# Forget heads: no term of the query in the scores, probabilities left unscaled, and a row of reciprocals through memory that multiplies the output

**Trace summary.** How to read it: one execution, slowest core, us unless ns; L and a number is a source line. 1 busy time by engine, 2 the same in 40 slices (tenths; PEclk the granted TensorE clock), 3 DMA queues, 4 the chain that set the end, 5 groups by cost and what they waited for, 6 DMA issues and landing times.

```text
span 1598.9 us, 21955 instructions
## 1 busy us (share of the span) xinstructions
PE 1578.9 (99%) x7856; PEld 1319.3 (83%) x7856; DVE 1109.2 (69%) x1805; ACT 734.8 (46%) x1270; POOL 170.4 (11%) x190
## 2 busy tenths in 40 slices
PE   9999999999999999999999999999999999999998
PEld 7888888888888888888878888887879888888887
DVE  7676998887688766655775889998667543444446
ACT  5536976765442322323552654446434432332234
POOL 0121300000400000000007950000000000000000
PEclk9999999999999999999999999999999999999999
DMA  5566612214545656443232222121432333233233
GB/s 174 182 177 176 152 49 60 67 54 139 230 135 181 210 176 217 172 140 98 79 119 92 80 73 53 60 67 54 141 96 67 106 99 98 92 101 96 92 101 110
DMA packets 50402, 186.44 MB, mean 117 GB/s; under 512 B 7096, under 2 KB 8888, under 8 KB 47888
## 3 DMA queue, kind: packets, MB, share of 16 engines
q1 hardware_dynamic: 39024, 135.96, 26.5%
q0 software_dynamic: 10608, 48.60, 9.7%
q10 hardware_dynamic: 688, 0.79, 0.1%
HBM read 175.83 MB, written 6.87 MB: 114 GB/s over the span
## 4 chain that ended last, share of the span: by engine, by line
PE 87%; DVE 8%; ACT 2%; issue 2%; DMA 1%; SPq 0%; DVEq 0%; ACTq 0%
PE ps L2318 19%; PE ps L2320 18%; PE ps L2319 18%; PE ps L2401 2%; PE ps L2403 2%; PE ps L2402 2%; PE ps L2601 2%; PE ps L2603 1%; PE ps L2602 1%; PE ps L2874 1%; PE ps L2875 1%; PE ps L2873 1%; PE ps L2560 1%; PE ps L2931 1%; DVE w_lo L1339 1%
## 5 line engine op out<-in xcount | busy, mean ns | idle before, releaser
L2318 PE MATMUL ps<-h_hi,w_hi 128*128 128x512 f32 x832 | 326.8, 393 | 1.2 <-DVE h_lo L1959 0.8
L2320 PE MATMUL ps<-h_hi,w_lo 128*128 128x512 f32 x832 | 324.0, 389 | 0.0
L2319 PE MATMUL ps<-h_lo,w_hi 128*128 128x512 f32 x832 | 323.8, 389 | 0.0
L1339 DVE TENSOR_TENSOR w_lo<-raw,w_hi 128x1024 fp32r<-128x1024 f32 x178 | 221.1, 1243 | 74.2 <-ACT w_hi L705 62.0
L638 ACT ACTIVATE w_hi<-raw 128x1024 fp32r<-128x1024 f32 x125 | 131.4, 1052 | 166.5 <-DMA raw<-in_panels 166.5
L2318 PEld LDWEIGHTS ps<-h_hi,w_hi 128*128 128x128 f32 x832 | 156.2, 188 | 36.9 <-issue 2.5
L2320 PEld LDWEIGHTS ps<-h_hi,w_lo 128*128 128x128 f32 x832 | 156.2, 188 | 32.8
L2319 PEld LDWEIGHTS ps<-h_lo,w_hi 128*128 128x128 f32 x832 | 156.2, 188 | 32.6 <-issue 0.7
L2318 PE MATMUL ps<-f_hi,w_hi 128*128 128x512 f32 x408 | 159.3, 391 | 0.0
L2320 PE MATMUL ps<-f_hi,w_lo 128*128 128x512 f32 x408 | 158.8, 389 | 0.0
L2319 PE MATMUL ps<-f_lo,w_hi 128*128 128x512 f32 x408 | 158.8, 389 | 0.0
(11 more groups left out here) (464 smaller groups left out, 3289.6 us busy)
## 6 DMA issues: line engine op xcount, KB each, us to landing
raw<-in_panels SPq DMA_DIRECT2D x250, 512.0 KB, 3.5
wm<-in_w_mod POOLq DMA_DIRECT2D x16, 1536.0 KB, 7.0
scratch_r<-scratch_t POOLq DMA_DIRECT2D x8, 320.0 KB, 5.6
kd<-k_hi POOLq DMA_DIRECT2D x16, 128.0 KB, 3.0
kd<-k_lo POOLq DMA_DIRECT2D x16, 128.0 KB, 3.5
bias<-scratch_c POOLq DMA_DIRECT2D x8, 256.0 KB, 3.7
bias<-scratch_r POOLq DMA_DIRECT2D x8, 256.0 KB, 3.0
X<-in_x POOLq DMA_DIRECT2D x1, 2048.0 KB, 8.4
```

Of the source, the lines that this page charges most:

```text
L1339: dve.tensor_tensor(w_lo[:, n % RING], raw[:, n % RING], w_hi[:, n % RING].bitcast(F32), ALU.subtract)\
L2318: pe.matmul(out, w_hi[:, u, b, :], hi[:, k, :N], start=start, stop=False)
L2319: pe.matmul(out, w_hi[:, u, b, :], lo[:, k, :N], start=False, stop=False)
L2320: ins = pe.matmul(out, w_lo[:, u, b, :], hi[:, k, :N], start=False, stop=stop)
```

**Timings so far.**

| what | value |
|---|---|
| median of 3 runs | 1600.64 us (1599.95 to 1603.01) |
| the profiled execution's own time | 1600.79 us |
| its span, first to last instruction | 1598.9 us |
| TensorE busy | 1578.9 us (99%) |
| VectorE busy | 1109.2 us (69%) |
| ScalarE busy | 734.8 us (46%) |
| attention stage of the forget heads | about 148 to 204 us |

**Computes.**

```python
def fox_attention(q, k, v, f_logit, b_f):
    ...
    log_f = jax.nn.log_sigmoid(f_logit.astype(jnp.float32) + b_f.astype(jnp.float32))
    c = jnp.cumsum(log_f, axis=1).transpose(0, 2, 1)
    ...
        s = jnp.einsum('bhqd,bkhd->bhqk', qi, k).astype(jnp.float32) * SCALE
        s = s + ci[..., None] - c[:, :, None, :]
        p = masked_softmax(s, kpos[None, :] <= qpos[:, None])
        return jnp.einsum('bhqk,bkhd->bqhd', p.astype(v.dtype), v)
```

**Patch.** Four things are done together.

1. The forget heads' scores get the broadcast row of the sums directly: VectorE's score instruction reads the bias buffer. `turn_c`, `c_q8` and `fox_bias` are gone. A bias buffer is free for the next row when the four scores of the head that read it are done.
2. The forget heads' probabilities are not normalized. The transposes wait for the exponentials. The 4 reciprocals a token tile are stored to memory by POOL (`o_rows`) and loaded as a row by token on 64 partitions, and `o_add` multiplies the head's output by it.
3. In POOL's order, `fox_keys(n)` now stands ahead of `bias_rows(n)`, with `o_rows(n - 3)` between them.
4. Step 0 has six gate pieces rather than five and step 2 four; in step 1 the gate is evacuated after the third score tile.

```diff
+    o_row = place("o_row", [P, T], F32, spare + 2048)
-    c_q8 = sml("c_q8", [P, NT, 8])
+    scratch_o = nc.dram_tensor("scratch_o", (8, P, NT), F32).ap()
+    def pieces_of(s):
+
+        return {0: 6, 2: 4}.get(s, GATE_PIECES[kind_of(s)])
...
             if n >= 2:
                 m = n - 2
-                if m < 8:
-                    gp.wait_ge(sem("fox_bias"), 4 * (m + 1))
-                else:
-                    gp.wait_ge(sem("scored"), 4 * (8 + 3 * (m - 8) + 3))
+                gp.wait_ge(sem("scored"), 4 * (m + 1) if m < 8 else 4 * (8 + 3 * (m - 8) + 3))
...
+        def o_rows(h):
+
+            gp.wait_ge(sem("fox_factor"), h + 1)
+            gp.dma_start(scratch_o[h], factor[:, h % 3, :]).then_inc(sem("rows_stored"), 16)
+            gp.wait_ge(sem("rows_stored"), 16 * (h + 3))
+            if h >= 2:
+                gp.wait_ge(sem("o_summed"), h - 1)
+            src = bass.AP(tensor=scratch_o.tensor, offset=h * T, ap=[[0, 64], [1, T]])
+            gp.dma_start(o_row[HALF[h % 2], :], src).then_inc(sem("o_row_loaded"), 16)
...
-            bias_rows(n)
             if n < 8:
                 fox_keys(n)
+            if 3 <= n < 8 + 3:
+                o_rows(n - 3)
+            bias_rows(n)
...
-        def fox_bias(s):
-
-            if s == 0:
-                act.wait_ge(sem("c_q_ready"), 1)
-            act.wait_ge(sem(f"bias_loaded_{s % 2}"), 16 * (s // 2 + 1))
-            if s >= 3:
-                act.wait_ge(sem("turned"), first_turn[s - 3] + NT)
-            for t in range(NT):
-                w = (t + 1) * P
-                act.activation(sb[big_of[s]][:, SB_AT[t]:SB_AT[t] + w], bias[:, s % 2, 0:w], ACT.Identity,
-                               bias=c_q8[:, t, s:s + 1]).then_inc(sem("fox_bias"), 1)
...
             if name == "n3":
-                act.wait_ge(sem("nsa_q_low"), 2)
-                fox_bias(0)
                 cmp_sums(1)
...
-            fox_bias(s + 1) if s + 1 < 2 * FOX_PAIRS else None
...
             if kind == "fox":
-                add = buf
+                add = bias[:, s % 2, 0:w]
...
+            if kind == "fox":
+                dve.wait_ge(sem("rows_stored"), 16 * s) if s >= 3 else None
+                dve.reciprocal(f, row_sum[:, s % 3, :]).then_inc(sem("fox_factor"), 1)
+                return
...
-            if not 0 <= s < NI or inst[s][0] == "cmp":
+            if not 0 <= s < NI or inst[s][0] in ("cmp", "fox"):
                 return
...
-            dve.tensor_tensor(o_sum[r, :], ps[r, 6 + half, :], o_sum[r, :], ALU.add).then_inc(sem("o_summed"), 1)
+            if kind_of(s) != "fox":
+                dve.tensor_tensor(o_sum[r, :], ps[r, 6 + half, :], o_sum[r, :], ALU.add).then_inc(sem("o_summed"), 1)
+                return
+            chain(dve.tensor_tensor(o_sum[r, :], ps[r, 6 + half, :], o_sum[r, :], ALU.add))
+            dve.wait_ge(sem("o_row_loaded"), 16 * (s + 1))
+            by_token = o_sum[r, :].rearrange("p (t q) -> p t q", q=P)
+            dve.tensor_tensor(by_token, by_token, o_row[r, :].rearrange("p (q t) -> p t q", t=NT), ALU.mult)\
+               .then_inc(sem("o_summed"), 1)
...
-            gate_at(s, 0, 1)
+            gate_at(s, 0, 1) if s != 1 else None
             score(s, 1)
             score(s, 2)
+            gate_at(s, 0, 1) if s == 1 else None
...
-        def turn_c():
-
-            pe.wait_ge(sem("c_summed"), 1)
-            for t in range(NT):
-                ins = pe.transpose(ps[:, 6, 8 * t:8 * t + 8], cum[:, t * P:(t + 1) * P], ident[0:8, 0:8])
-            ins.then_inc(sem("rows_turned"), 1)
...
-            if j == 0:
-                pe.wait_ge(sem("normed"), s + 1)
+            if j == 0 and kind_of(s) == "fox":
+                pe.wait_ge(sem("exp_done"), NT * (s + 1))
+            elif j == 0:
+                pe.wait_ge(sem("normed"), s + 1 - 2 * FOX_PAIRS)
...
             gate_fill(s, 4)
+            gate_fill(s, 5) if s == 0 else None
```

More of the change, by code:

```diff
@@ L393, in build @@
     GATE_PIECES = {"fox": 5, "cmp": 4, "slc": 4, "win": 4, None: 8}
+    def pieces_of(s):
+        return {0: 6, 2: 4}.get(s, GATE_PIECES[kind_of(s)])
     GATE_FILL, GATE_ENDS, _at, _skip = {}, {}, 0, False
     for s in range(NI + 2):
-        for n in range(GATE_PIECES[kind_of(s)]):
+        for n in range(pieces_of(s)):
             if _skip:
@@ L617, in _ @@
             gp.dma_start(scratch_f[h], factor[:, h % 2, :]).then_inc(sem("rows_stored"), 16)
-            gp.wait_ge(sem("rows_stored"), 16 * (h + 3))
+            gp.wait_ge(sem("rows_stored"), 16 * (h + 11))
             gp.wait_ge(sem("factor_loaded"), 16 * h) if h else None
@@ L1294, in _ @@
         act.wait_ge(sem("last_factor"), 1)
+        act.wait_ge(sem("rows_turned"), 2)
+        act.activation(y_rows[:, 0, 0:T], ps[:, 5, :], ACT.Copy, scale=last_r[:, 0:1]).then_inc(sem("rows_by_scalar"), 1)
         act.wait_ge(sem("rows_turned"), 3)
-        act.activation(y_rows[:, 0, 0:T], ps[:, 5, :], ACT.Copy, scale=last_r[:, 0:1]).then_inc(sem("rows_by_scalar"), 1)
-        act.wait_ge(sem("rows_turned"), 4)
         act.activation(y_rows[:, 0, T:D], ps[:, 7, :], ACT.Copy, scale=last_r[:, 0:1]).then_inc(sem("rows_by_scalar"), 1)
@@ L1445, in _ @@
                 dve.wait_ge(sem("rows_turned"), 1)
-                dve.tensor_scalar(c_q8[:], ps[:, 6, 0:32].rearrange("p (t h) -> p t h", h=8), -1.0, None, ALU.mult)\
-                   .then_inc(sem("c_q_ready"), 1)
-                dve.wait_ge(sem("rows_turned"), 2)
                 chain(dve.tensor_copy(gate_t[:], ps[:, 7, 0:P].rearrange("p (t h) -> p t h", h=32)[:, :, 8:32]))
@@ L1488, in score_room @@
         def score_room(s):
[L1490 to L1498, removed]
+            kind, n = inst[s][0], load_of(s)
+            dve.wait_ge(sem(f"bias_loaded_{n % 2}"), 16 * (n // 2 + 1))
+            prev = [r for r in range(s) if (inst[r][0] == "cmp") == (kind == "cmp")]
+            if len(prev) >= 3:
+                dve.wait_ge(sem("turned"), first_turn[prev[-3]] + len(turns(prev[-3])))
         def score(s, t):
@@ L1526, in normalize_factor @@
             f = factor[:, s % 3, :]
+            if kind == "fox":
+                dve.wait_ge(sem("rows_stored"), 16 * s) if s >= 3 else None
+                dve.reciprocal(f, row_sum[:, s % 3, :]).then_inc(sem("fox_factor"), 1)
+                return
+            dve.wait_ge(sem("rows_stored"), 16 * s) if 2 * FOX_PAIRS <= s < 2 * FOX_PAIRS + 3 else None
             chain(dve.reciprocal(f, row_sum[:, s % 3, :]))
@@ L1537, in normalize_tiles @@
         def normalize_tiles(s, tiles):
-            if not 0 <= s < NI or inst[s][0] == "cmp":
+            if not 0 <= s < NI or inst[s][0] in ("cmp", "fox"):
                 return
-            f = (factor if inst[s][3] is None else factor2)[:, s % 3, :]
+            f = factor2[:, s % 3, :]
             for t in tiles:
@@ L2073, in factor2_of @@
             dve.wait_ge(sem("exp2_done"), 2 * (w + 1))
-            dve.wait_ge(sem("rows_stored"), 16 * (h + 1)) if h >= 2 else None
+            dve.wait_ge(sem("rows_stored"), 16 * (h + 9)) if h >= 2 else None
             dve.reciprocal(factor[:, h % 2, :], row_sum[:, h % 2, :]).then_inc(sem("o_factor"), 1)
@@ L2295, in _ @@
         dve.wait_ge(sem("last_factor"), 1)
+        dve.wait_ge(sem("rows_turned"), 2)
+        dve.tensor_scalar(y_rows[:, 1, 0:T], ps[:, 6, :], last_r[:, 1:2], None, ALU.mult).then_inc(sem("rows_by_vector"), 1)
         dve.wait_ge(sem("rows_turned"), 3)
-        dve.tensor_scalar(y_rows[:, 1, 0:T], ps[:, 6, :], last_r[:, 1:2], None, ALU.mult).then_inc(sem("rows_by_vector"), 1)
-        dve.wait_ge(sem("rows_turned"), 4)
         dve.tensor_scalar(y_rows[:, 1, T:D], ps[:, 4, :], last_r[:, 1:2], None, ALU.mult).then_inc(sem("rows_by_vector"), 1)
@@ L2495, in _ @@
             if name == "c2":
-                turn_c()
                 turn_gate()
```

**Predicted.** TensorE, busy 1578.9 of 1598.9 us, was taken to bound the kernel, with VectorE nearly as full. Gains of -1.79 and losses of +2.5 gave net +0.7, so 1601.5 us; own range 1600.1 to 1602.5, wide range 1598.4 to 1604.0.

**After the run.** The edit hardly moved the run time (+0.19%).

The changed kernel takes 1603.1 us at the median of 20 runs, the kernel before 1600.5 us in the same sitting: ratio 1.0019, 95% interval 1.0012 to 1.0025. That is 2.6 us slower; the ratio lies just inside the 0.2% that the forecast counted as no change, its interval on both sides of it. One of the 20 runs took 1679.9 us at a mean granted clock of 0.892 and stays out of the ratio, and five more lie at 1604.7 to 1606.0 us and a clock of 0.998, for which no trace was kept. The profiled execution took 1603.16 us, its span is 1601.4.

What follows compares the result with a forecast made beforehand.

Steps and rivals of the forecast that it cites:

- rival of the late bias row: POOL waits for its store, so the bias row lands late for the scores: 1603.5 or 1605.5 us, chance 0.13.
- turn of sums, fold, gate pieces: Before and in the first steps: transposes removed -0.27, fold no longer waiting behind the first bias block -0.99, gate pieces -0.15.
- step 3: Step scoring head 3: multiply ahead of the gate's evacuation delays TensorE, +1.1 less 0.2 of lighter work, +0.9 us.
- step 5: Step scoring head 5: multiply adds 1.1 to an existing gate wait, ScalarE gives back about 0.2: +0.9 us.
- step 7: Third score product, held up by VectorE's backlog before, is freed by the two lighter steps ahead: -0.38 us.
- steps 8 to 10: Step 9's multiply pushes the low half of the transposed probabilities back 1.1, lighter steps return 0.4: +0.7 us.
- Gate evacuation in step 1: Evacuation stands behind the third score tile, so TensorE's wait for it stays; the new gate pieces give -0.15 us.
- The multiply at 1.08: VectorE's 64x512 multiply reading a row with a step of four, taken as 1.08 us from a like row.
- The store and its wait at 161.0.: On POOL, first store's answer 1.7 us after the key copies end at 159.3, so the bias row is hidden at the median.
- Step 10's own 1.1 meets the spare time from 220 on: 0: VectorE's added multiply in step 10 costs nothing, as VectorE has 4 us in 40 to spare from 220 on.
- rival of the backlog that outlives step 10: VectorE's 2.2 us from steps 9 and 10 meet gate and panel work at step 11: +1.1, 1602.6 us, chance 0.15.
- covered multiply: Rival: freed ScalarE and lighter VectorE hide the multiply in steps 3, 5 and 9: 1599.0 or 1598.5 us, chance 0.27.

Runs made afterwards that it cites:

- sums_early_before: The kernel before with only ScalarE's copy of the compression sums moved ahead of the first head's bias block: 1599.2 us against 1600.0, ratio 0.9997.
- old_pieces: The changed kernel with the old gate pieces and the old place of step 1's evacuation: 1603.4 us against 1600.0 for the kernel before, ratio 1.0022.
- bias_ahead_plain_row: The changed kernel, bias row issued ahead of the store's wait, multiply reading its row without the step of four (wrong tokens): 1600.4 us against 1600.0 before.
- bias_ahead: The changed kernel with POOL issuing each head's bias row ahead of the wait for the store: 1602.2 us against 1600.4 for the kernel before, ratio 1.0011.
- scores_alone: The change without its second part, probabilities normalized as before and no row of reciprocals: 1599.1 us against 1600.4 for the kernel before, ratio 0.9992.
- late_in_forget_steps: The changed kernel, bias row ahead of the store's wait and multiply late in VectorE's steps 3 to 7 only: 1602.1 us against 1600.0 before.
- late_token_order: The changed kernel with bias row ahead, multiply later in steps 3 to 8, reciprocals stored by token in 4-byte pieces: 1636.3 us against 1600.4 before.
- bias_ahead_mul_late: The changed kernel, bias row ahead of the store's wait and multiply late in VectorE's step, steps 8 to 10 included: 1605.7 us against 1600.4 before.

**Why the prediction was right, and where it was not.**

It said 1601.5, and 1603.1 was measured: inside the wide range (1598.4 to 1604.0), which takes in the rival of the late bias row, and outside the range of its own terms (1600.1 to 1602.5). It had the direction of the change, but +0.7 became +2.6. One of its signs of being wrong came true, VectorE's waits for bias rows; and of what was to show it, the wait near 170 is 1.46 rather than 0.7 to 1, and TensorE leaves step 11 later by 2.8 rather than 0.7. Term by term, forecast against the shift in the table:

| term | forecast | after |
|---|---|---|
| turn of sums, fold, gate pieces | -1.41 | -1.34 |
| step 3 | +0.9 | +1.72 |
| steps 4, 6 | 0 | 0.00 |
| step 5 | +0.9 | +1.35 |
| step 7 | -0.38 | -0.49 |
| steps 8 to 10 | +0.7 | +1.62 (in step 13; +1.42 in step 10) |
| sum | +0.7 | +2.86 |

The medians differ by 2.6, and the profiled executions by 2.4.

- **The gains.** Right. The fold starts 1.24 earlier (146.62 against 147.86), of which 0.26 is the turn of the sums. sums_early_before shows 0.98 to 1.02 for the fold by itself.
- **Gate evacuation in step 1.** Right: the wait stays, 0.94 against 0.87. The term of -0.15 for the gate pieces is not shown; old_pieces, without it, is no later ahead of step 3.
- **The multiply at 1.08.** Right, 1.088, because the row with the same step of four was in the trace of before. The rule that calls such a stride free (the Trainium skill, "SBUF — State Buffer", section "Door 1: The DMA port swizzle") isn't borne out: without the step it takes 0.686. For such a multiply the forecast gives 1600.1 in one place and 1600.3 in another; its terms make it 1600.3, and bias_ahead_plain_row measured 1600.4.
- **Steps 3 and 5.** The mechanism was right: the multiply pushes the evacuation back. With the bias row in time, bias_ahead, step 5 costs 0.90, the forecast's number, and step 3 costs 1.20: its first score tile starts at 167.50, and not at the forecast's 166.9. In scores_alone it starts at 167.03, some 0.4 earlier against TensorE; the profile names TensorE's transposes (L2567) as what it waits for, and why it must isn't shown. TensorE then waits 1.4 for the evacuation at most.
- **"The store and its wait at 161.0."** This step failed. The 1.7 us a wait came from a place where no copies stand ahead of the store. Here POOL waited 3.71 us behind the key copies, the load was issued at 163.44 rather than 161.0, and the first score tile of step 3 came at 167.92 and not at 166.9. The rival had put its deciding point at 1.6 us more in store and landing together; the store alone took 2.0 more. But its price, 2.0 or 4.0, was too high: the row was late by some 0.5 against what TensorE allowed, in steps 3 and 5 each, and cost 0.8 (medians) to 1.0 (shifts) in all.
- **"Step 10's own 1.1 meets the spare time from 220 on: 0", and 0.4 given back before step 9.** This sizes the last term, and it failed by 0.9, about as much as the row. TensorE waits 1.05 in step 9 as forecast (1.1). The 0.4 did come back, 0.49 between 206.79 and 213.28, but the forecast did not count that the multiply costs as much in step 8 (a wait of 0.26, +1.24 to +1.73). Step 10 loses 0.3 and the step behind it 0.2, where the forecast had 0. The spare time of an average over 40 us is no spare time at its start. VectorE in the changed kernel from 212 to 220, and in the kernel before behind 220:

```profile
212.00:220.00 8.00, 6.95 (x42) 5.67 (x41) 7.87 (x22) 6.64 (x21) 0.00 (x0) 1.00 0.31 83
```

```profile
220.00:224.00 4.00, 4.00 (x27) 3.52 (x27) 3.62 (x10) 2.02 (x5) 0.54 (x1) 1.00 0.21 51
224.00:228.00 4.00, 4.00 (x26) 3.42 (x25) 3.93 (x18) 2.04 (x8) 0.00 (x0) 1.00 0.41 145
```

Of the 4 us to spare, only 0.45 lie ahead of 228. So the rival of the backlog that outlives step 10 came true in part, with 0.2 behind step 10 and 0.3 in it.

The covered multiply is ruled out: steps 3 and 5 lose by it, and moved behind the evacuation in steps 3 to 7 it leaves the measured time where it was. That the time lies in the wide range doesn't bear out the terms: the losses were undersized by 1.3 in steps 3 and 5 and by 0.9 in steps 8 to 10, both the same way, and the range held because it allowed for the late row. With the row in time, the case that the forecast reckoned with, the kernel comes to 1602.2 (bias_ahead), near the top of its own range. What isn't settled is why steps 8 to 10 of late_in_forget_steps lose 0.6 more than those of bias_ahead: the trace shows a wait of 0.82 in step 8 behind a copy of ScalarE that comes late, but no run took that away by itself.

**What to carry to other kernels.**

Normalizing afterwards trades several cheap instructions for one dearer one, and its place in the queue and its length decide, not the sum of busy time: look at what stands behind the new instruction, and whether the steps that follow still have the saving. A long wait in a profile is worth only what lies beyond the next thing that would have ended it. Take the price of a round trip from a place where the same traffic is ahead of it in the queue, and never let an unrelated load stand behind its wait. When a change has parts, time the parts alone: here scores_alone (-1.3, its interval just reaching zero) and the whole (+2.6) have opposite signs. The one run here that joins the row in time, the reciprocals of the right tokens and a multiply without the step, late_token_order, lost far more to its store than it could win.

**What the hardware showed.**

- A 2 KB store lands in 1.7 us at the median ahead of 512 KB of copies that POOL issues, in 4.0 behind them, and in 8.7 in pieces of 4 bytes instead of 16 (7.3 to 10.7, with and without copies ahead).
- A 64x512 multiply on VectorE takes 1.088 us when one operand is read with a step of four values, 0.686 without.
- A few idle microseconds of TensorE cost more than themselves in bias_ahead_mul_late: with 3.2 idle in the 8 us from 220 on the granted clock was 0.60 in the next 4, and 1.00 again behind them.
